# Silu'd tiles written in phase order, seven convolution eviction buffers, three block weight buffers, and one queue for the copies into the convolution's blocks, in an eight-core hybrid decoder step

## The chip, the cores and the metric

The kernel runs on all 8 cores of one Trainium2 chip. Every core runs the same program on its own data: one prompt of 2048 tokens and 16 sample sequences of 4 tokens, with all weights. The cores exchange nothing. The time is device microseconds of the slowest core, from the first to the last instruction and what lies around it. A core has five engines with a queue of instructions each: TensorE (PE), VectorE (DVE), ScalarE (ACT), GpSimd (POOL) and SyncE (SP, which here only issues DMAs). POOL issues DMAs too. They are ordered by semaphores alone.

## The reference

```python
for layer in range(4):
    if layer % 2 == 0:
        xp, hp, _ = pool_gate_layer(xp, ...)       # causal pooling || chunked spatial gating
    else:                                          # layers 1 and 3: Conformer convolution
        h = rmsnorm(x, g_norm)
        z = h @ w_pw1                              # (B, L, 2048)
        glu = z[..., :1024] * jax.nn.sigmoid(z[..., 1024:])
        c, new_hist = causal_dwconv(glu, hist, w_dw, b_dw)     # depthwise, width 31
        c = jax.nn.silu(layernorm(c, ln_g, ln_b))
        x = x + c @ w_pw2
    x = sqrelu_ffn(x, norm_ffn[layer], w1, w2)     # x + square(relu(rmsnorm(x) @ w1)) @ w2
y = rmsnorm(x, norm_final)
```

The same is done for the sample tokens, with the last 30 rows of the convolution's input read from a state. `d_model` is 1024, the MLP's width 4096. Inputs are f32; the kernel multiplies in bf16 and sums in f32.

## The kernel before

Activations `X` lie as 8 chunks of 128 channels by 2112 tokens, f32, in SBUF for the whole run; `A` holds a bf16 matrix of the same shape. Tokens are handled in five tiles: four of 512 (t = 0 to 3) and one of 64 sample tokens (t = 4). `ring` has four pages of 16 KB a partition for weights; in a convolution layer, after the first projection, all four pages together are `Dv`, the f32 result of the convolution.

A matmul group is 8 matmuls of 128x128 by 128x512 into one of the 8 PSUM banks (line 631). The order of work on every engine is written out by hand as a Python program per engine; every wait is a semaphore count, and a wait blocks all that stands behind it on that engine. A bank that is taken again waits for the one who read it last.

What matters here is the convolution layer (layers 1 and 3), `pe_c`, `act_c`, `dve_c`, `pool_c`, `sp_c`:

1. *First projection and gate.* For each tile and chunk c, two groups, a sigmoid on ACT and a product on DVE (line 1335), which writes `stage` in phases: token 8s+q goes to place (q, s), so that 8 phases q of 256 tokens each lie apart.
2. *Shuffle.* For each of 64 blocks (16 channels by 8 phases are 128 partitions), one DMA copies 64 KB from `stage` to `gluP`. SP issues five of each chunk's eight (line 583), POOL three, as soon as that chunk's last gate is done. SP then writes a small state, `ncp` (line 434), from the tile `gl`.
3. *Convolution.* Block blk needs five 128x128 weight matrices, which DVE builds into `dgs` (line 1350, two buffers); PE does five matmuls of 256 columns (line 830) and five of 16 for the sample (line 833), two blocks to a bank, three banks in turn. ACT evicts each block with its bias to one of NEV = 5 buffers `evs` (line 1051). SP copies the buffer into `Dv` (line 444: 128 KB, 128 partitions to 16). `evs` lies on the bytes of `gl`, so the first five evictions wait until `ncp` has landed.
4. *Sums.* When the eight blocks of chunk c have landed in `Dv` (`conv_landed`), DVE copies tiles 0 and 1 of it to bf16 (line 1358), ACT squares them (line 1042), and PE adds both up over channels with a matrix of 1/1024 (lines 809 and 812). In DVE's order these copies stand after block 8c+11's turn, that is between the builds of blocks 8c+12 and 8c+13.
5. *Layer norm, Silu, second projection.* For each tile, DVE takes the variance, subtracts the mean (line 1391) and multiplies by the root (line 1398), four chunks at a time; ACT does logarithm, exponential and then Silu (line 1075) into `A`. `Dv` is in phases and Silu's output view turns it back to token order: `oct_` writes bf16 elements 16 bytes apart. PE multiplies by `pw2` into PSUM, and DVE adds to `X` (line 1165). The sums of tiles 2 and 3 stand between the groups of tile 0.
6. *MLP.* Four quarters; `hidden` and `outer` alternate over tiles. Where a norm of the next tile is due, DVE adds each of the 8 chunks of `outer` and then applies the norm to one chunk (line 1153); PE's next `hidden` waits for the eighth.

Of the kernel before, what the change touches and what calls it, by code (L numbers as in the profile page):

```python
# [22 lines left out]
ND = 5  # L23
HALO = 4
GC = HALO + SEQ // 8
NEV = 5
NSH = 5
# [70 lines left out]
def write_program(tables):  # L98
# [44 lines left out]
    def signal(name):  # L143
# [10 lines left out]
    d_sh = [[signal("d_sh%d_%d" % (c, j)) for j in range(2)] for c in range(8)]  # L154
# [12 lines left out]
        signal(n) for n in ("sigm", "stgs", "convw", "convsq", "meansq", "silued", "clog", "croot"))  # L167

# [17 lines left out]
    eps_t = sb("eps_t", [128, 1])  # L186

    n_rt, s_rt = sb("n_rt", [128, 512]), sb("s_rt", [128, NS])
    WORKB = 41728
# [42 lines left out]
    hs_s = wview(26624, [8, NS], BF16)  # L232
# [3 lines left out]
    sgs = [wview(27648 + 2048 * j, [512], F32) for j in range(2)]  # L236
    stg_s = wview(31744, [8, 4, NSEQ], BF16)
    gl = wview(33792, [8, NS], F32)
    csv = wview(26624, [NB, NSEQ], F32)
    evs = [wview(30720 + 1024 * j, [256], F32) for j in range(NEV)]  # L240
    sqb = [wview(35840 + 1024 * j, [512], BF16) for j in range(2)]
    cvb = [n_rt[:, 256 * j:256 * j + 256].bitcast(BF16) for j in range(2)]
    dgs = [wview(37888 + 1280 * j, [ND, 128], BF16) for j in range(2)]
    wPs = [wview(40448 + 640 * j, [8, ND * 8], BF16) for j in range(2)]
# [144 lines left out]
    def sp_ab_params(l):  # L389
        i = l // 2  # L390
        if l > 0:
            SP.wait_ge(*csum.at(("p", l - 1, 3, 7)))
# [25 lines left out]
    def sp_c(l):  # L418
# [11 lines left out]
        for c in range(8):  # L430
            shuffle_in(SP, 0, l, c, 0, NSH)
# [3 lines left out]
        for blk in range(NB):  # L435
# [3 lines left out]
            if blk == 32:  # L439
                for cc in range(8):  # L440
                    SP.wait_ge(*d_sh[cc][0].at((l, NSH - 1)))
                    SP.wait_ge(*d_sh[cc][1].at((l, 7)))
# [92 lines left out]
    def pool_ws(l):  # L535
        i = l // 2
        if l > 0:
            POOL.wait_ge(*csum.at(("p", l - 1, 3, 7)))
# [3 lines left out]
    def pool_ab(l):  # L542
        if l > 0:
            POOL.wait_ge(*csum.at(("p", l - 1, 3, 7)))
# [34 lines left out]
    def shuffle_in(eng, j, l, c, i0, i1):  # L579

        eng.wait_ge(*glu.at((l, 3, c)))
        for i in range(i0, i1):
            eng.e.dma_start(out=gluP[:, 8 * c + i, HALO:GC], in_=stage[16 * i:16 * i + 16, c, :, :]
                            ).then_inc(*d_sh[c][j].up((l, i), 16))
# [4 lines left out]
    def pool_c(l):  # L589
# [188 lines left out]
    def pe_c(l):  # L778
# [24 lines left out]
        def sums(c, pair):  # L803
            for t in pair:
                if c == 0:
                    pe_take(("lm", l, t), cnorm, (l, t, 1, "mean"), ps_mean(t))
# [11 lines left out]
        for blk in range(NB):  # L818
            c = blk // 8
            if blk % 8 == 0:  # L820
                PE.wait_ge(*d_sh[c][0].at((l, NSH - 1)))
                PE.wait_ge(*d_sh[c][1].at((l, 7)))
# [5 lines left out]
            dg = dgs[blk % 2]  # L828
# [7 lines left out]
            if blk % 8 == 5 and c:  # L836
                sums(c - 1, (0, 1))
        sums(7, (0, 1))

        def group(t, o, b):  # L840
            pe_take(("p", l, t, o), xnew, ("p", l, t, o), b)
            mm8(psum[:, b, :], lambda k: pw2[:, k, o * 128:(o + 1) * 128],
                lambda k: Av[:, k, 512 * t:512 * t + 512]).then_inc(*csum.up(("p", l, t, o)))

        PE.wait_ge(*d_pw2.at(l))
        PE.wait_ge(*silued.at((l, 0, 7)))
# [3 lines left out]
        PE.wait_ge(*silued.at((l, 1, 7)))  # L850
# [3 lines left out]
        pe_norm(("f", l, 0))  # L854
        b = pe_take(("ls", l), cstat, (l, "s", "sub"))
        PE.wait_ge(*cvcopy.at((l, "s")))
        PE.wait_ge(*convsq.at((l, "s")))
        for x, src in ((0, cvb_s), (1, sqb_s)):
            for c in range(8):
# [699 lines left out]
```

## Time and profile before

| | us |
|---|---|
| median of the 3 runs shown (3219.24, 3244.81, 3005.8) | 3219.24 |
| the profiled execution | 3001.8 |
| its span, slowest core | 3000.5 |
| the eight cores' spans | 2989.6 to 3000.5 |
| TensorE busy in the span | 2680.3 (89%) |
| VectorE, ScalarE, GpSimd busy | 1467.0, 943.3, 207.6 |
| mean granted TensorE clock (share of 2.4 GHz), by core | 0.952 to 0.954 |

The page cuts the span into 40 slices of 75 us. TensorE is 90% busy or more in nearly all of them; it falls to tenths 6, 7, 4, 6 in the slices from 750 to 1125 us and to 5, 4, 6, 8 from 2250 us, where the two convolution layers lie. In a row of the trace, a time is from the span's start; what stands in brackets is how long the engine was idle before it and who released it.

### The profile page before, as it was taken

To read this page: it belongs to the slowest core of one execution; us is meant where nothing else is said; L and a number is where in the kernel's file an instruction comes from. 1 tells how busy PE (TensorE), PEld (TensorE's weight loads), DVE (VectorE), ACT (ScalarE), POOL (GpSimd) and SP (SyncE) were. 2 spreads that over 40 slices of the span, in tenths; PEclk is the share of its full clock that TensorE was granted. 3 is DMA by queue.
4 is the path that set the end of the run, shared out by engine and by line. 5 is a ranking of instruction groups with operands and counts; after the bars stand their busy time and mean duration, and the time that the engine had idled before them with its cause. 6 is when DMAs were issued, how large, how long until landed. Compare 5 with 4: busy or idle time off the path is not lost.

```text
span 3000.5 us, 41700 instructions; the slowest of 8 cores (2989.6 to 3000.5 us)
## 1 busy us (share of the span) xinstructions
PE 2680.3 (89%) x15375; PEld 1285.2 (43%) x15375; DVE 1467.0 (49%) x2266; ACT 943.3 (31%) x1284; POOL 207.6 (7%) x251
## 2 busy tenths in 40 slices
PE   4999999999674699999999999999995468999997
PEld 2444444444351334444444444444443323444443
DVE  4875434353235554343577554444442555543446
ACT  3432112123238731111334322112332594211122
POOL 2320000000100000000032100000001000000000
PEclk9999999999877899999999999999998689999998
DMA  9153421302650523123030711312217307023003
GB/s 203 28 77 49 57 29 29 57 1 22 109 94 8 88 38 57 13 45 45 3 54 8 118 28 30 57 21 36 17 31 122 62 2 112 8 50 52 6 1 116
DMA packets 169669, 148.57 MB, mean 50 GB/s; under 512 B 66720, under 2 KB 134688, under 8 KB 169376
## 3 DMA queue, kind: packets, MB, share of 16 engines
q0 software_dynamic: 87536, 97.36, 22.4%
q1 hardware_dynamic: 81936, 48.55, 7.8%
q8 instruction: 128, 2.10, 0.3%
q14 instruction: 69, 0.57, 0.1%
HBM read 204.11 MB, written 14.15 MB: 73 GB/s over the span
## 4 chain that ended last, share of the span: by engine, by line
PE 80%; DVE 5%; ACT 5%; DMA 5%; issue 3%; SPq 1%; DVEq 0%; POOL 0%; ACTq 0%; POOLq 0%
PE psum L631 77%; ACT A L1075 4%; DMA ring<-work 2%; PE psum L830 1%; DMA ncp<-work 1%; DMA work<-wsTs 1%; DVE A L1144 1%; DVE A L1153 1%; PE psum L812 1%; PE psum L809 1%; ACT work L919 0%; DVE X L1153 0%; DVE X L1165 0%; ACT work L1051 0%; SPq L444 0%
## 5 line engine op out<-in xcount | busy, mean ns | idle before, releaser
L631 PE MATMUL psum<-A,ring 128*128 128x512 bf16 (+1 forms) x6400 | 1173.4, 344 | 29.0 <-DVE A L1153 20.8
L631 PE MATMUL psum<-work,ring 128*128 128x512 bf16 (+1 forms) x6400 | 1156.3, 342 | 2.5 <-DVE work L1153 2.5
L631 PEld LDWEIGHTS psum<-A,ring 128*128 128x128 bf16 x6400 | 540.9, 98 | 642.7 <-issue 52.4
L631 PEld LDWEIGHTS psum<-work,ring 128*128 128x128 bf16 x6400 | 538.8, 98 | 606.5 <-issue 3.4
L919 ACT ACTIVATE work<-psum 128x512 f32<-128x512 f32 x528 | 315.0, 597 | 1461.5 <-PE psum L631 1452.9
L1165 DVE TENSOR_TENSOR X<-psum,X 128x512 f32<-128x512 f32 x660 | 452.4, 690 | 456.1 <-PE psum L631 455.7
L1189 DVE TENSOR_TENSOR work<-psum,work 128x512 bf16<-128x512 f32 x528 | 362.5, 691 | 576.2 <-ACT work L919 575.9
L631 PE MATMUL psum<-A,work 128*128 128x512 bf16 (+1 forms) x640 | 134.3, 372 | 99.8 <-ACT A L1075 85.4
L830 PE MATMUL psum<-A,work 128*128 128x256 bf16 x640 | 105.8, 307 | 87.0 <-DVE work L1350 47.7
L1075 ACT ACTIVATE A<-ring,pcols_sb 128x512 bf16<-128x512 f32 x64 | 153.5, 2745 | 0.1
L1153 DVE SCALAR_TENSOR_TENSOR A<-X,pcols_sb,n_rt 128x512 bf16<-128x512 f32 x192 | 142.9, 756 | 7.9 <-ACT n_rt L904 7.9
L454 POOL DMA_DIRECT2D ring<-ffn_w x48 | 42.2, 885 | 1313.1 <-PE psum L631 1009.8
L631 PEld LDWEIGHTS psum<-A,work 128*128 128x128 bf16 x640 | 56.9, 104 | 173.1 <-issue 125.8
L891 ACT ACTIVATE A<-X 128x2048 bf16<-128x2048 f32 (+1 forms) x63 | 109.2, 1761 | 42.0 <-DMA X<-xT 30.8
L1335 DVE TENSOR_TENSOR ring<-psum,work 128x512 bf16<-128x512 f32 x64 | 44.2, 691 | 138.8 <-PE psum L631 118.1
L1350 DVE TENSOR_TENSOR work<-blk_sb,work 128x640 bf16<-128x640 bf16 x128 | 61.4, 490 | 98.7 <-PE psum L833 97.9
L830 PEld LDWEIGHTS psum<-A,work 128*128 128x128 bf16 x640 | 60.6, 107 | 108.4 <-issue 93.4
L1051 ACT ACTIVATE work<-psum,pcols_sb 128x256 f32<-128x256 f32 x128 | 55.3, 472 | 142.9 <-PE psum L833 79.0
L1144 DVE TENSOR_TENSOR A<-A 128x2048 bf16<-128x2048 bf16 (+5 forms) x105 | 78.6, 750 | 28.1 <-ACT A L891 20.4
L631 PE MATMUL psum<-ring,A 128*128 128x512 bf16 (+1 forms) x272 | 66.5, 405 | 19.3 <-DVE A L1153 13.3
L1027 ACT ACTIVATE work<-psum 128x512 f32<-128x512 f32 x66 | 39.3, 596 | 139.7 <-PE psum L631 134.9
L572 POOL TENSOR_TENSOR work<-work 128x526 f32<-128x526 f32 (+7 forms) x70 | 74.2, 1059 | 14.7 <-ACT work L993 6.4
(111 smaller groups left out, 993.8 us busy)
## 6 DMA issues: line engine op xcount, KB each, us to landing
ring<-ffn_w POOLq DMA_DIRECT2D x32, 1024.0 KB, 16.7
ring<-ffn_w POOLq DMA_DIRECT2D x16, 2048.0 KB, 19.9
ring<-work SPq DMA_DIRECT2D x128, 128.0 KB, 3.9
ring<-c_w_pw POOLq DMA_DIRECT2D x4, 2048.0 KB, 16.3
yT<-X SPq DMA_DIRECT2D x8, 1024.0 KB, 4.2
ring<-ab_w_in POOLq DMA_DIRECT2D x6, 1024.0 KB, 15.0
X<-xT SPq DMA_DIRECT2D x3, 2048.0 KB, 23.7
A<-ring SPq DMA_DIRECT2D x80, 64.0 KB, 2.5
```

The source lines that it names most:

```text
L572: POOL.e.tensor_tensor(out=sl(dst, lo, L), in0=sl(cur, lo, L), in1=sl(cur, lo - sh, L - sh), op=ALU.add).then_inc(*summed.up((l, T, g, ste ...
L631: ins = PE.e.matmul(out, lhsT=lhs(k), rhs=rhs(k), start=(k == 0), stop=(k == 7), skip_group_check=True)
L830: PE.e.matmul(psum[:, b, 256 * (blk % 2):256 * (blk % 2) + 256], lhsT=dg[:, d, :], rhs=gluP[:, blk, HALO - d:GC - d], start=(d == 0), stop ...
L891: ACT.e.activation(out=norm_dst(key)[:, lo:hi, :], in_=X[:, lo:hi, t.x0:t.x0 + t.n], func=AF.Square).then_inc(*squared.up(key + (hi,)))
L919: ACT.e.activation(out=rbs[n % 2], in_=psum[:, banks.of["h", l, q, ti, j], :], func=AF.Relu).then_inc(*relued.up((l, q, ti, j)))
L1051: ACT.e.activation(out=evs[blk % NEV], in_=psum[:, banks.of["cv", l, blk // 2], 256 * (blk % 2):256 * (blk % 2) + 256], func=AF.Identity, ...
L1075: ACT.e.activation(out=oct_(Av[:, c, 512 * t:512 * t + 512]), in_=cv(c, t), func=AF.Silu, scale=pc(PC_CLG + 8 * i + c), bias=pc(PC_CLB + 8 ...
L1144: DVE.e.tensor_tensor(out=sq[:, 0:w, :], in0=sq[:, 0:w, :], in1=sq[:, w:2 * w, :], op=ALU.add).then_inc(*added.up(key + (w,) if w > 1 else ...
L1153: DVE.e.scalar_tensor_tensor(out=out, in0=x, scalar=pc(norm_gain(key) + c), in1=r, op0=ALU.mult, op1=ALU.mult).then_inc(*normed.up(key + ( ...
L1165: DVE.e.tensor_tensor(out=x, in0=ps, in1=x, op=ALU.add).then_inc(*xnew.up(key))
L1189: DVE.e.tensor_tensor(out=hb[:, j, :] if ti < 4 else hb[:, :, :NS], in0=psum[:, banks.of["h", l, q, ti, j], :] if ti < 4 else smp(psum[:, ...
L1350: DVE.e.tensor_tensor(out=dgs[blk % 2].rearrange("p d (c r) -> p d c r", r=8), in0=blk8[:].unsqueeze(1).to_broadcast([128, ND, 16, 8]), in ...
```

## The change

- `silu` writes `A` through `by8` rather than `oct_`: consecutive elements, tokens in phase order. The second projection's result is therefore in phase order, and `dve_add` for it reads PSUM through a view that turns it back (for the sample tile too).
- NEV goes from 5 to 7. Buffers 3 to 6 lie on the end of `pw2`, so `pw2` is loaded in two parts: chunks 0 to 5 at once, 6 and 7 when the last block has landed. `gl` moves away from `evs`: the first evictions now wait for the last gate product, and `sample_in` on DVE takes over the wait for `ncp` and the sample's copies.
- `dgs` goes from 2 to 3 buffers; DVE builds two blocks ahead.
- All 64 shuffle copies are issued by SP.
- The copies and squares of chunk c now stand at block 8c+15 on DVE and ACT (before: 8c+11), and PE's sums after block 8c+17 (before: 8c+13).
- The norm's two passes work on two chunks at a time (eight instructions a tile, each half as long), interleaved for tile 0. Roots of tile 0 and 1 are taken one after the other; two tiny activations load the tables of logarithm and Silu ahead of need.
- PE's order at the end of a convolution layer is tile 2, tile 3, sample (before: 2, sample, 3), tile by tile with waits per chunk in the first group; the sample's statistics stand between groups of tile 2. ACT, DVE follow. The loads of the next even layer wait for the sample's group now.
- Where a norm of the next tile is applied between additions (MLP and even layers), `dve_apply` stands ahead of `dve_add`.

```diff
-NEV = 5
-NSH = 5
+NEV = 7
...
-    evs = [wview(30720 + 1024 * j, [256], F32) for j in range(NEV)]
+    evs = [wview(off + 1024 * j, [256], F32) for off, n in ((30720, 3), (12288, 4)) for j in range(n)]
-    dgs = [wview(37888 + 1280 * j, [ND, 128], BF16) for j in range(2)]
+    dgs = [wview(35840 + 1280 * j, [ND, 128], BF16) for j in range(3)]
...
         for c in range(8):
-            shuffle_in(SP, 0, l, c, 0, NSH)
+            shuffle_in(l, c)
...
-        for c in range(8):
-            shuffle_in(POOL, 1, l, c, NSH, 8)
         POOL.wait_ge(*cacc.at((l, 3, 7)))
-        POOL.e.dma_start(out=pw2, in_=w_pw2_d[i].rearrange("(kc p) n -> p kc n", p=128)).then_inc(*d_pw2.up(l, 16))
+        POOL.e.dma_start(out=pw2[:, 0:6, :], in_=pw2_v[:, 0:6, :]).then_inc(*d_pw2.up((l, 0), 16))
         for c in range(2, 8):
             POOL.wait_ge(*built.at((l, 8 * c - 9)))
             load_wP(l, c)
+        conv_landed(POOL, l, NB - 1)
+        POOL.e.dma_start(out=pw2[:, 6:8, :], in_=pw2_v[:, 6:8, :]).then_inc(*d_pw2.up((l, 1), 16))
...
-            if blk % 8 == 5 and c:
-                sums(c - 1, (0, 1))
+            if blk % 8 == 1 and c > 1:
+                sums(c - 2, (0, 1))
+        sums(6, (0, 1))
         sums(7, (0, 1))
...
             else:
-                ACT.wait_ge(*d_gl.at((l, "p")))
-                ACT.wait_ge(*d_shs.at(l))
+                ACT.wait_ge(*glu.at((l, "new", 7)))
...
-            ACT.e.activation(out=oct_(Av[:, c, 512 * t:512 * t + 512]), in_=cv(c, t), func=AF.Silu,
+            ACT.e.activation(out=by8(Av[:, c, 512 * t:512 * t + 512]), in_=cv(c, t), func=AF.Silu,
...
+        if sig is csum:
+            q = 8 if ti < 4 else 4
+            x = x.rearrange("p (s q) -> p s q", q=q) if ti < 4 else x.rearrange("p c (s q) -> p c s q", q=q)
+            ps = ps.rearrange("p (q s) -> p s q", q=q) if ti < 4 else ps.rearrange("p c (q s) -> p c s q", q=q)
         DVE.e.tensor_tensor(out=x, in0=ps, in1=x, op=ALU.add).then_inc(*xnew.up(key))
...
-                dve_add(oacc, ("o", l, q, ti, o), ti)
                 if key:
                     dve_apply(key, o)
+                dve_add(oacc, ("o", l, q, ti, o), ti)
...
-            if blk >= 2:
-                DVE.wait_ge(*conv.at((l, blk - 2)))
+            if blk >= 3:
+                DVE.wait_ge(*conv.at((l, blk - 3)))
...
-            if blk % 8 == 3 and blk > 8:
+            if blk % 8 == 7 and blk > 8:
                 conv_landed(DVE, l, blk // 8 * 8 - 1)
                 copies(blk // 8 - 1, (0, 1))
...
-        def four(g, t):
-            return Dv[:, 4 * g:4 * g + 4, :, 64 * t:64 * t + 64]
+        def two(g, t):
+            return Dv[:, 2 * g:2 * g + 2, :, 64 * t:64 * t + 64]
```

SP's queue in a convolution layer, from the shuffle to the copies into `Dv`, before:

```order
L583 DMA A<-ring 128x1x256 x40
L434 DMA ncp<-work 1024x1x32
L444 DMA ring<-work 16x8x256 x64
```

and now:

```order
L582 DMA A<-ring 128x1x256 x64
L434 DMA ncp<-work 1024x1x32
L443 DMA ring<-work 16x8x256 x64
```

The 24 copies that stood on POOL now stand ahead of `ncp` and of every copy into `Dv`.

ScalarE from the last block's squares to the first Silu of tile 1, before (L1042 squares, L1063 the mean's square, L1068 and L1071 the root, L1075 Silu):

```order
L1042 ACTIVATE work<-ring 128x512 x2
L1063 ACTIVATE work<-psum 128x512 x2
L1068 ACTIVATE work<-work,eps_t 128x512 x2
L1071 ACTIVATE work<-work 128x512 x2
L1075 ACTIVATE A<-ring,pcols_sb 128x8x64 x8
```

and now (L1046 squares, L1085 a table's load, L1066 the mean's square, L1071 and L1074 the root, L1078 Silu):

```order
L1046 ACTIVATE work<-ring 128x512 x4
L1085 ACTIVATE warm<-eps_t 128x1
L1066 ACTIVATE work<-psum 128x512
L1071 ACTIVATE work<-work,eps_t 128x512
L1074 ACTIVATE work<-work 128x512
L1066 ACTIVATE work<-psum 128x512
L1071 ACTIVATE work<-work,eps_t 128x512
L1074 ACTIVATE work<-work 128x512
L1085 ACTIVATE warm<-eps_t 128x1
L1078 ACTIVATE A<-ring,pcols_sb 128x512 x8
```

The whole root of tile 1 stands ahead of tile 0's first Silu, as it did, but its variance now comes from a later place on DVE, and Silu's output is one run of 512 elements instead of 8 by 64.

VectorE from the last block's copies to the norm of tile 1, before (L1384 variance, L1391 minus the mean, L1398 times the root, L1363 the sample's result):

```order
L1384 TENSOR_TENSOR work<-psum,work 128x512 x2
L1391 TENSOR_TENSOR ring<-ring,psum 128x32x64 x2
L1398 TENSOR_TENSOR ring<-ring,work 128x32x64 x2
L1363 TENSOR_TENSOR work<-psum,pcols_sb 128x512
L1391 TENSOR_TENSOR ring<-ring,psum 128x32x64 x2
L1398 TENSOR_TENSOR ring<-ring,work 128x32x64 x2
```

and now (L1403, L1410, L1417, L1381):

```order
L1403 TENSOR_TENSOR work<-psum,work 128x512
L1410 TENSOR_TENSOR ring<-ring,psum 128x16x64 x2
L1417 TENSOR_TENSOR ring<-ring,work 128x16x64
L1410 TENSOR_TENSOR ring<-ring,psum 128x16x64
L1417 TENSOR_TENSOR ring<-ring,work 128x16x64
L1410 TENSOR_TENSOR ring<-ring,psum 128x16x64
L1417 TENSOR_TENSOR ring<-ring,work 128x16x64 x2
L1403 TENSOR_TENSOR work<-psum,work 128x512
L1381 TENSOR_TENSOR work<-psum,pcols_sb 128x512
L1410 TENSOR_TENSOR ring<-ring,psum 128x16x64 x4
L1417 TENSOR_TENSOR ring<-ring,work 128x16x64 x4
```

The variance of tile 1 moved behind all eight passes of tile 0.

## Rows read from the trace of the kernel before

**Rows 1.** TensorE's waits over the span: total us, times, longest us

```profile
PE psum L631 <- ACT A L1075: 85.4, 6, 28.4
PE psum L830 <- DVE work L1350: 47.7, 16, 6.2
...
PE psum L631 <- DVE A L1153: 34.1, 16, 7.2
PE psum L830 <- ACT work L1051: 33.3, 2, 17.1
```

**Rows 2.** Busy time by stretch: length, PE, PEld, DVE, ACT, POOL, PEclk, DMA share, GB/s

```profile
812.00:908.00 96.00, 64.74 (x612) 46.63 (x612) 32.99 (x73) 36.97 (x81) 2.64 (x5) 0.78 0.57 93
816.00:824.00 8.00, 3.16 (x46) 2.68 (x44) 1.48 (x3) 2.91 (x8) 0.00 (x0) 0.91 1.12 125
```

**Rows 3.** SP's timeline, layer 1: start us, elapsed us, line, count

```profile
739.63 16.11 SPq L428 DMA_DIRECT2D work<-work  x25
766.23 27.36 SPq L583 DMA_DIRECT2D A<-ring  x40
```

**Rows 4.** DMA issues of layer 1's head and of line 444: KB each, us to landing

```profile
work<-c_w_pw POOLq DMA_DIRECT2D x1, 2048.0 KB, 18.3
...
ncp<-work SPq DMA_DIRECT2D x1, 128.0 KB, 17.7
...
L444 SPq DMA_DIRECT2D ring<-work x64: 547/558/642, 812.1 to 901.9; - x64
...
DMA to landing us min/median/max: 3.0/3.9/5.8
```

**Rows 5.** TensorE's timeline in the convolution, fast and slow blocks

```profile
866.20 0.71 PE L830 MATMUL psum<-A,work 128*128 128x256 bf16 x5
...
866.87 0.71 PE L830 MATMUL psum<-A,work 128*128 128x256 bf16 x5
...
871.41 1.23 PE L830 MATMUL psum<-A,work 128*128 128x256 bf16 x5 [2.83 <-DVE work L1350]
```

**Rows 6.** Timeline from the last landing to the MLP, layer 1

```profile
905.64 0.76 DVE L1358 CAST n_rt<-ring 128x512 bf16<-128x512 f32 x2 [8.56 <-DMA ring<-work]
...
909.21 1.28 ACT L1068 ACT_TABLE_LOAD   x1 [0.44 <-DVE work L1384]
909.65 4.48 DVE L1391 TENSOR_TENSOR ring<-ring,psum 128x2048 f32<-128x2048 f32 x2
910.51 1.34 ACT L1068 ACTIVATE work<-work,eps_t 128x512 f32<-128x512 f32 x2
...
917.70 18.55 ACT L1075 ACTIVATE A<-ring,pcols_sb 128x512 bf16<-128x512 f32 x8
...
936.50 3.57 PE L631 MATMUL psum<-A,work 128*128 128x512 bf16 x8 [28.42 <-ACT A L1075]
...
1040.59 13.98 PE L631 MATMUL psum<-A,ring 128*128 128x512 bf16 x64
```

**Rows 7.** Groups of instructions from 908 to 1060 us, by form: busy, mean ns

```profile
L1075 ACT ACTIVATE A<-ring,pcols_sb 128x512 bf16<-128x512 f32 x32 | 76.7, 2751 | 0.0
...
L1042 ACT ACTIVATE work<-ring 128x512 bf16<-128x512 f32 x16 | 11.3, 752 | 1.5 <-PE psum L812 1.5
...
L891 ACT ACTIVATE A<-X 128x2048 bf16<-128x2048 f32 x4 | 7.4, 1906 | 0.0
...
L1108 ACT ACTIVATE A<-work,pcols_sb 128x64 bf16<-128x64 f32 x8 | 2.9, 519 | 0.0
```

**Rows 8.** The page's groups: two VectorE operations on PSUM

```profile
L1165 DVE TENSOR_TENSOR X<-psum,X 128x512 f32<-128x512 f32 x660 | 452.4, 690 | 456.1 <-PE psum L631 455.7
...
L1335 DVE TENSOR_TENSOR ring<-psum,work 128x512 bf16<-128x512 f32 x64 | 44.2, 691 | 138.8 <-PE psum L631 118.1
```

**Rows 9.** TensorE's timeline in the MLP of layer 1

```profile
1089.06 12.25 PE L631 MATMUL psum<-A,ring 128*128 128x512 bf16 x56 [1.60 <-DVE A L1153]
...
1148.47 2.03 PE L631 MATMUL psum<-A,ring 128*128 128x64 bf16 x64 [1.14 <-DVE A L1153]
```

More of the change, by code:

```diff
@@ L153, in write_program @@
     d_wP = [signal("d_wP%d" % j) for j in range(2)]
-    d_sh = [[signal("d_sh%d_%d" % (c, j)) for j in range(2)] for c in range(8)]
+    d_sh = [signal("d_sh%d" % c) for c in range(8)]
     d_ev = [signal("d_ev%d" % j) for j in range(NEV)]
@@ L577, in pool_ab, with shuffle_in @@
                 POOL.e.tensor_copy(a_ext[:, :, 0:15], a_ext[:, :, 512:527]).then_inc(*halo.up((l, T + 1)))
[L579 to L584, printed above, removed]
+    def shuffle_in(l, c):
+        SP.wait_ge(*glu.at((l, 3, c)))
+        for i in range(8):
+            SP.e.dma_start(out=gluP[:, 8 * c + i, HALO:GC], in_=stage[16 * i:16 * i + 16, c, :, :]
+                            ).then_inc(*d_sh[c].up((l, i), 16))
     def load_wP(l, c):
@@ L805, in sums @@
                 if c == 0:
[L806 removed]
+                    pe_take(("lm", l, t), cnorm, (l, t, 3, "mean"), ps_mean(t))
                     pe_take(("lq", l, t), cstat, (l, t), ps_sq(t))
@@ L835, in pe_c, with group @@
             ins.then_inc(*conv.up((l, blk)))
-            if blk % 8 == 5 and c:
-                sums(c - 1, (0, 1))
+            if blk % 8 == 1 and c > 1:
+                sums(c - 2, (0, 1))
+        sums(6, (0, 1))
         sums(7, (0, 1))
[L840 to L846, printed above, removed]
+        def group(t, o, b=None):
+            b = pe_take(("p", l, t, o), xnew, ("p", l, t, o), b)
+            for k in range(8):
+                if o == 0:
+                    PE.wait_ge(*silued.at((l, t, k)))
+                    PE.wait_ge(*d_pw2.at((l, k // 6)))
+                ins = PE.e.matmul(psum[:, b, :], lhsT=pw2[:, k, o * 128:(o + 1) * 128],
+                                  rhs=Av[:, k, 512 * t:512 * t + 512], start=(k == 0), stop=(k == 7), skip_group_check=True)
+            ins.then_inc(*csum.up(("p", l, t, o)))
         for o in range(8):
@@ L1087, in act_c @@
         mean_square(3)
+        roots((2, 3))
+        for c in range(8):
+            silu(2, c)
         ACT.wait_ge(*d_sos.at(l))
@@ L1091, in act_c @@
         act_squares(("f", l, 0), 1)
-        roots((2, 3))
-        for c in range(8):
-            silu(2, c)
         for c in range(8):
@@ L1405, in dve_c @@
         variance(0)
-        variance(1)
         minus_mean(0, 0)
@@ L1409, in dve_c @@
         times_root(0, 0)
+        minus_mean(0, 2)
         times_root(0, 1)
+        minus_mean(0, 3)
+        times_root(0, 2)
+        times_root(0, 3)
+        variance(1)
         sample_in(1)
-        minus_mean(1, 0)
-        minus_mean(1, 1)
-        times_root(1, 0)
-        times_root(1, 1)
+        for g in range(4):
+            minus_mean(1, g)
+        for g in range(4):
+            times_root(1, g)
         for o in range(8):
@@ L1446, in dve_c @@
                             ).then_inc(*cnorm.up((l, "s")))
+        dve_add_chunks(("f", l, 1))
         for o in range(8):
-            add(2, o)
             dve_apply(("f", l, 0), o)
-        dve_add_chunks(("f", l, 1))
+            add(3, o)
         add(4, 7)
-        for o in range(8):
-            add(3, o)
     pe_program()
```

125 lines of the change are left out of this document (67 added, 58 removed).

## The prediction, made before the changed kernel had run

> **What bounds the kernel now.** I read TensorE's waits first, since the page has it busy for 89% of the span. The reader is to see four of them [rows 1]: 85.4 us for Silu, 47.7 us for the convolution's block weights, 33.3 us for the first evictions, 34.1 us for norms. The first three all lie in the two convolution layers, half in each, so I follow layer 1 and double.
>
> *Convolution, 812 to 908 us.* TensorE is busy 64.7 of 96 us, VectorE 33, ScalarE 37 [rows 2]: no engine is full. The wait for weights is a wait for landings in disguise: the builds stand on VectorE behind copies that wait until a chunk has landed in `Dv`, as the 8.56 us before the last copies show [rows 6].
>
> *Head.* ScalarE's first eviction waits for `ncp`, which took 17.7 us to land because the 18.3 us load of `pw2` ran beside it [rows 4]. TensorE, six blocks ahead at most, waited too.
>
> *Norm and Silu, 905 to 1041 us.* TensorE stands 28.4 us before its first projection group, while ScalarE does 8 Silus in 18.55 us [rows 6]. A Silu takes 2751 ns; squaring the same input view into a contiguous buffer takes 752 ns [rows 7]. The sample's Silu, 64 elements with the same kind of scattered bf16 output, takes 519 ns [rows 7]. So it is the output's stride that costs, about 5 ns an element ((2751 - 519)/448), not the function.
>
> **The change, part by part.** Times with a plus are from the last landing in `Dv`, which was at about 905.4 us (the copies that wait for it start at 905.64) [rows 6].
>
> *Head and convolution.* `ncp` no longer holds evictions. But SP now issues 64 shuffle copies where it issued 40. Back to back it needs 0.644 us each (16.11/25) and started at 766.23 [rows 3]: 41 us, to 807.4, where it was done at 793.6. `ncp` and every copy into `Dv` stand behind that, so the first of these is issued near 808.2 instead of 812.1 [rows 4]. `ncp` is on the same queue ahead of it; what that costs is between nothing and its 17.7 us [rows 4]. Since a quarter less of `pw2` is loaded here, and earlier, I take 2 to 3 us. The first landing comes at about 814, where it was 812.1 plus some 3.4. **The head gives about 1.5 us**, not the 17.7 us of the wait.
>
> Then the pace. With the copies queued, between 816 and 824 us, they moved 125 GB/s at a DMA share above 1 [rows 2]: 131,072 bytes in 1.05 us. TensorE needs 0.67 us a block (866.87 - 866.20) [rows 5] and 0.88 us for four sums (12.25/56 each) [rows 9] every eight blocks, that is 0.78 us a block. SP needs about 0.65. So with seven buffers, which cover the 3.0 to 3.9 us to landing [rows 4], the copies themselves set the pace: 8.4 us for eight blocks against 11.7 now (93.3 us from 812.1 to the landing at 905.4, over 64 blocks). The copies and squares of a chunk now wait with eight blocks in hand, and a third weight buffer lets builds run past them. TensorE still stops some 2 us in eight blocks. A block at half clock takes 1.23 us for its first five matmuls instead of 0.71 [rows 5], which is slower than a copy; the mean clock here was 0.78 [rows 2]. I add 3 us a layer for that. Last landing: 814 + 63 x 1.05 + 3 = 883. **Gain 22 us a layer**; bounds 28 (no clock loss, landing from 811) and 0 (TensorE at half clock most of the time keeps the old pace).
>
> The rate is weighed against a rule. The Trainium skill (SBUF — State Buffer, "Door 1: The DMA port swizzle") says that DMA bandwidth depends on how many of SBUF's 16 ports the partitions reach, 435 GB/s over all; 16 neighbouring partitions, as in a copy into `Dv`, reach four. By that an estimate is 109 GB/s, 1.2 us a copy, 10 us more a layer and 2901 us in all. The row's 125 GB/s is of the same kind and somewhat better, so the row is used.
>
> *Norm and Silu.* A Silu is priced at 0.75 us, like the squares [rows 7]; below by the 0.6 us that a pass of 512 elements takes without any wait, above by its old 2.75. A pass over two chunks costs 1.12 us (4.48/4) [rows 6]; logarithm or exponential 0.67 (1.34/2), a table load 1.28 [rows 6].
> - Passes start at +4.5 (before +4.3). Eight passes and tile 1's variance (0.69, as an addition [rows 8]) take VectorE to +14.2. ScalarE's root of tile 1 stands ahead of Silu: two operations and a table, +17. Silus to +23, followed by TensorE chunk by chunk: its first group ends at +23 (before +34.7).
> - Tile 1's passes end at +24; the copies for tiles 2 and 3 come next. Eight times a group and four sums, 12 matmuls of 0.219 us [rows 9], are 21 us. ScalarE's share per step falls from 4.3 us (two squares, one Silu) to 2.3, so that TensorE, not ScalarE, sets this stretch: to +46.
> - Tile 1's groups: 14 us, to +60. Meanwhile VectorE does two variances, eight passes, eight additions (16 us), ScalarE tile 2's Silus to +63.
> - Tile 2 from +63, tile 3 after it with Silus long done: 28 us, plus 1 or 2 for a bank that waits for an addition: +92. This is where the 16 Silus in a row went.
> - At the end something else is late: VectorE does not start norm and additions of tile 3 before the squares of the next norm, which ScalarE does after the sample's Silus (two of 1.9 us [rows 7]), near +89. Eight times 0.69 + 0.75 back to back, some 10 us, put the norm at +100. The MLP begins there.
> - Half clock after each stop: 4 us. MLP at +104 where it was +135.2 (1040.59) [rows 6]. **Gain 31 us a layer**, bounds 20 and 38.
>
> The additions of this projection read PSUM at a stride of 256 bytes now. The gate's product reads PSUM at 32 bytes and takes 691 ns, an ordinary addition 690 [rows 8], so I cost it at nothing. The last quarter of `pw2` is loaded after the last landing; a quarter of 18.3 us [rows 4] is hidden under the 17 us before the first Silu. The first MLP weights are issued after Silu of tile 3, some 30 us ahead of need as before.
>
> *Norms ahead of additions.* TensorE waits 1.60 us for the eighth norm seven times, and 1.14 us four times with the sample's [rows 9]: 15.8 us of the 34.1 [rows 1]. The last norm stands behind the last addition there. In the new order it is done while the last group runs. **Gain 15 us** in all; bounds 8 and 16. The rest of the 34.1 is at the start and in other places and stays.
>
> **Sum.** 3001.8 - 2 x (22 + 31) - 15 = 2881 us. This stands against the profiled execution. Of the three runs shown the lowest, 3005.8, agrees with it; the median, 3219.24, is 7% above it, and I forecast for executions like the profiled one.
>
> **Rivals.**
> - *The convolution keeps its pace* (0.14). TensorE's stops now come at the sums and may hold its clock at half; eight blocks then need 11 us. For it: mean clock 0.78. Against it: the stop shrinks. Without the 22 us: 2925.
> - *The copies are not the bound* (0.08): with wider spread in flight they go faster and TensorE's 0.78 us a block rules. Landing at 864, 19 us earlier a layer: 2843. Against it: 125 GB/s whenever copies queue.
> - *Silu stays long* (0.07), because its input in `Dv` costs, not its output. Only the earlier start would remain, and the squares put between tiles 2 and 3 take it back: 3001.8 - 44 - 16 = 2942. Against it: the squares read the same view at 752 ns.
> - *The stride moves to VectorE* (0.05): an addition from PSUM at 256 bytes costs what a scattered write does. The Trainium skill, same page and section, gives PSUM lines of 8 bytes and says that non-contiguous patterns there slow matmuls; by that rule the additions might suffer, and the 691 ns at 32 bytes disagree. At a Silu's 2.75 us, 2.06 more, 32 additions a layer less 9 us of slack in the first tile (eight steps of 2.6 us, of which copies and addition now fill 1.45) cost 57 us: 2994. At the sample Silu's price (519/64 = 8.1 ns an element, 4.15 us) 102 us a layer: 3084, slower than before. It turns at 2.87 us an addition.
> - *As forecast* (0.66); its own range is 2860 to 2905.
>
> **How the numbers follow.** A difference under 2%, 60 us, can't be told from no change. The forecast, the first two rivals and a little of the third lie below 2942: 0.90 faster. Most of the third and the cheap form of the fourth are within 2%: 0.08. The dear form is slower: 0.02. A range from 2848 to 2930 takes in the forecast, the first rival and part of the second, and leaves out about 0.17.
>
> **What would show it.** Silu near 0.7 us; VectorE's additions still 0.69; landings 1.05 us apart and a DMA share near 1 from 814 to 883; SP issuing shuffles until 807 while evictions already stand ready; the first projection group about 17 us after the last landing; 1.60 us waits gone from the MLP. Wrong: landings further apart, or TensorE's clock near half through the convolution; additions over 1 us; MLP weights landing after the MLP could start.

## The result, and the profile after

| us | before | changed |
|---|---|---|
| runs of the comparison | 3219.24, 3244.81, 3005.8, 3003.68 | 2887.08, 2884.55, 3021.08, 3103.43 |
| median of the four | 3112.52 | 2954.08 |
| profiled execution (span) | 3001.8 (3000.5) | 2887.08 (2886.0) |

The changed kernel is faster: ratio 0.9604, 95% interval 0.9563 to 0.9646. Some executions of any kernel here have the four cores of one die at a lower clock (in 3103.43 at 0.88 to 0.89, the other die at 0.97), and every ratio, always to the kernel before, and every comparison below are made from the others. Of those, the changed kernel's stand at 2884.55 and 2887.08, 3.6 and 6.1 us above the predicted 2881. The median, 2954.08, is outside the predicted range all the same.

TensorE's waits over the span of the changed kernel (total us, times, longest us) answer to [rows 1]. Lines have moved: the block matmuls of L830 are L829 now, the last projection's groups, formerly L631 too, are L846, Silu is L1078, and the norm that L631 waits for is L1164:

```profile
PE psum L829 <- ACT work L1054: 37.3, 3, 20.0
PE psum L846 <- ACT A L1078: 33.2, 12, 15.1
PE psum L631 <- DVE A L1164: 25.5, 7, 7.2
PE psum L809 <- DVE n_rt L1374: 20.5, 11, 5.2
PE psum L812 <- ACT work L1046: 10.6, 10, 1.7
```

Silu's 85.4 us are down to 33.2. The 47.7 us for block weights are down to 2.9; the waits for copies of landed chunks grew from 11.3 to 20.5 us, those for their squares from 5.7 to 10.6. The first evictions cost 37.3 us where they cost 33.3. Norms cost 25.5 in 7 waits where it was 34.1 in 16: the waits of 1.60 and 1.14 us of [rows 9] are no longer there, but two new ones of 4.50 and 4.48 us stand at the start of the MLPs that follow a convolution layer.

SP's timeline in layer 1 (start us, elapsed us, line, count), to compare with [rows 3, 4], and the single shuffle issues (shortest, median and longest ns):

```profile
763.86 47.55 SPq L582 DMA_DIRECT2D A<-ring  x64
811.51 0.62 SPq L434 DMA_DIRECT2D ncp<-work  x1
812.28 68.29 SPq L443 DMA_DIRECT2D ring<-work  x64
```

```profile
L582 SPq DMA_DIRECT2D A<-ring x64: 544/601/3295, 763.9 to 810.8; - x64
```

The 64 shuffles keep SP busy for 47.55 us, 0.743 each on average, a single one up to 3.3 us. The first copy into `Dv` is issued 48.4 us after the first shuffle (before: 812.1 - 766.23 = 45.9); in layer 3 it is 45.2 (before 45.1). After that copies leave every 1.07 us (68.29/64) where it was 1.40 (812.1 to 901.9).

The same stretch by windows (length, PE, PEld, DVE, ACT, POOL, PEclk, DMA share, GB/s) and by DMA issues (KB each, median us to landing), to compare with [rows 2, 4]:

```profile
812.00:886.00 74.00, 50.65 (x548) 38.45 (x548) 28.69 (x65) 33.00 (x72) 2.64 (x5) 0.85 1.05 123
820.00:828.00 8.00, 5.71 (x63) 4.23 (x61) 2.98 (x8) 4.24 (x9) 0.00 (x0) 0.90 1.23 127
```

```profile
ring<-work SPq DMA_DIRECT2D x64, 128.0 KB, 6.6
...
work<-c_w_pw POOLq DMA_DIRECT2D x1, 1536.0 KB, 16.1
...
ncp<-work SPq DMA_DIRECT2D x1, 128.0 KB, 3.0
```

The DMA share (the time that packets took, over the time of 16 engines) is 1.05 on average, where it was 0.57; of nine stretches of 8 us from 812 on, one has 0.59 and the others 0.99 to 1.23. A copy takes 6.6 us to land where it took 3.9: the copies queue, at 123 GB/s, and they look like the bound now, which is tested below.

From the last landing to the MLP, layer 1, against [rows 6], and the groups against [rows 7, 8]:

```profile
885.92 0.76 DVE L1374 CAST n_rt<-ring 128x512 bf16<-128x512 f32 x2 [6.41 <-DMA ring<-work]
...
902.46 5.74 ACT L1078 ACTIVATE A<-ring,pcols_sb 128x512 bf16<-128x512 f32 x8
...
903.50 4.01 PE L846 MATMUL psum<-A,work 128*128 128x512 bf16 x6 [15.14 <-ACT A L1078]
...
974.32 2.55 DVE L1155 TENSOR_TENSOR A<-A 128x2048 bf16<-128x2048 bf16 x3 [7.83 <-ACT A L895]
...
978.28 3.29 PE L631 MATMUL psum<-A,work 128*128 128x64 bf16 x64 [2.97 <-DVE X L1181]
...
986.50 16.82 PE L631 MATMUL psum<-A,ring 128*128 128x512 bf16 x64 [4.50 <-DVE A L1164]
```

```profile
L1181 DVE TENSOR_TENSOR X<-psum,X 128x512 f32<-128x512 f32 x27 | 17.9, 685 | 9.9 <-PE psum L846 9.9
```

Eight Silus take 5.74 us where they took 18.55. TensorE begins 17.6 us after the last landing, chunk by chunk, and the MLP 100.6 us after it (before 134.9). The 27 additions of this projection between 905 and 980 us take 685 ns each although they read PSUM at 256 bytes; all 660 additions of this form in the kernel take 689.

Two stages tell where the time went. "Convolution" is from SP's first shuffle to VectorE's first cast after the last landing; "tail" from that cast to the MLP's first matmul. Both are differences of start times in the profiled execution, on its slowest core (core 1 in the run of Silu alone). The time is the median of the executions compared.

| kernel | time us | convolution, layers 1 and 3 | tail, layers 1 and 3 |
|---|---|---|---|
| before | 3002.0 | 139.4, 136.8 | 134.9, 134.7 |
| changed | 2885.8 | 122.1, 117.5 | 100.6, 100.6 |
| before, Silu alone | 2928.7 | 134.3, 137.7 | 96.7, 96.6 |
| changed, Silu undone | 2957.7 | 118.9, 114.9 | 139.3, 139.3 |
| before, norm first | 2983.1 | 133.4, 139.9 | 134.8, 134.7 |
| changed, buffers undone | 2885.3 | 119.8, 117.2 | 100.1, 100.7 |
| changed, place undone | 2899.6 | 126.8, 125.3 | 100.1, 100.1 |
| changed, both undone | 2917.7 | 135.8, 134.9 | 100.6, 100.4 |
| changed, shuffles split | 2855.7 | 106.2, 105.5 | 100.0, 101.3 |
| changed, wide copies | 2849.4 | 102.5, 101.3 | 100.3, 100.0 |
| changed, every eighth partition | 2848.6 | 101.3, 100.4 | 100.3, 100.6 |
| changed, norm of tile 3 first | 2862.4 | 118.9, 117.0 | 93.5, 93.8 |
| split and norm of tile 3 | 2841.0 | 106.7, 103.0 | 94.5, 94.1 |
| all three | 2820.0 | 96.0, 95.6 | 92.9, 94.2 |

Convolution stages of one kernel differ by up to 6.5 us between its two layers; tails by under 1.5. Of the 114.5 us between the two spans, 36.6 lie in the convolutions, 68.4 in the tails, and 9.5 in the rest.

### The profile page after: what moved, and what is told of

The parts are those of the page before. It is cut to its first block, busy times and chain, and to the rows that moved or that the text cites. A ratio compares the mean times of both kernels' runs of the same rounds, so it can differ in the third digit from the quotient of the medians.

```text
span 2886.0 us, 41835 instructions; the slowest of 8 cores (2871.6 to 2886.0 us)
## 1 busy us (share of the span) xinstructions
PE 2662.6 (92%) x15375; PEld 1278.7 (44%) x15375; DVE 1463.9 (51%) x2298; ACT 841.1 (29%) x1288; POOL 184.9 (6%) x205
## 4 chain that ended last, share of the span: by engine, by line
PE 78%; DVE 7%; DMA 5%; issue 3%; SPq 3%; ACT 3%; DVEq 0%; POOL 0%; ACTq 0%; POOLq 0%
PE psum L631 75%; DMA ring<-work 3%; SPq L582 3%; DVE A L1155 1%; DMA work<-wsTs 1%; PE psum L846 1%; DVE A L1164 1%; DVE X L1181 1%; DVE ring L1417 1%; PE psum L829 1%; ACT A L895 1%; ACT work L923 0%; DVE X L1164 0%; DVE ring L1410 0%; PE psum L812 0%
## 5 line engine op out<-in xcount | busy, mean ns | idle before, releaser
L631 PE MATMUL psum<-A,ring 128*128 128x512 bf16 (+1 forms) x6400 | 1180.4, 345 | 22.4 <-DVE A L1164 14.0
L631 PE MATMUL psum<-work,ring 128*128 128x512 bf16 (+1 forms) x6400 | 1156.3, 342 | 2.5 <-DVE work L1164 2.5
L631 PEld LDWEIGHTS psum<-A,ring 128*128 128x128 bf16 x6400 | 542.5, 99 | 640.5 <-issue 53.5
L631 PEld LDWEIGHTS psum<-work,ring 128*128 128x128 bf16 x6400 | 539.0, 98 | 606.3 <-issue 3.4
L846 PE MATMUL psum<-A,work 128*128 128x512 bf16 x512 | 123.4, 391 | 34.4 <-ACT A L1078 33.2
L1164 DVE SCALAR_TENSOR_TENSOR A<-X,pcols_sb,n_rt 128x512 bf16<-128x512 f32 x192 | 142.3, 753 | 13.5 <-ACT n_rt L908 13.5
L829 PE MATMUL psum<-A,work 128*128 128x256 bf16 x640 | 98.2, 295 | 47.4 <-ACT work L1054 37.3
L846 PEld LDWEIGHTS psum<-A,work 128*128 128x128 bf16 x512 | 50.5, 99 | 105.0 <-issue 50.7
L829 PEld LDWEIGHTS psum<-A,work 128*128 128x128 bf16 x640 | 57.1, 103 | 59.5 <-issue 50.1
L631 PE MATMUL psum<-ring,A 128*128 128x512 bf16 (+1 forms) x272 | 65.6, 401 | 17.5 <-DVE A L1164 11.5
L1031 ACT ACTIVATE work<-psum 128x512 f32<-128x512 f32 x66 | 39.3, 595 | 139.4 <-PE psum L631 134.6
L627 PE MATMUL psum<-A,ones_b 128*128 128x512 bf16 (+1 forms) x35 | 12.9, 372 | 44.2 <-DVE A L1155 44.1
```

Source lines behind the costliest of these rows:

```text
L631: ins = PE.e.matmul(out, lhsT=lhs(k), rhs=rhs(k), start=(k == 0), stop=(k == 7), skip_group_check=True)
L829: PE.e.matmul(psum[:, b, 256 * (blk % 2):256 * (blk % 2) + 256], lhsT=dg[:, d, :], rhs=gluP[:, blk, HALO - d:GC - d], start=(d == 0), stop ...
L846: ins = PE.e.matmul(psum[:, b, :], lhsT=pw2[:, k, o * 128:(o + 1) * 128], rhs=Av[:, k, 512 * t:512 * t + 512], start=(k == 0), stop=(k == ...
L1164: DVE.e.scalar_tensor_tensor(out=out, in0=x, scalar=pc(norm_gain(key) + c), in1=r, op0=ALU.mult, op1=ALU.mult).then_inc(*normed.up(key + ( ...
```

## The experiments

### Silu alone, and Silu undone

The kernel before, with Silu's write pattern and the addition's read pattern of the change and nothing else of it (the sample's likewise):

```diff
-            ACT.e.activation(out=oct_(Av[:, c, 512 * t:512 * t + 512]), in_=cv(c, t), func=AF.Silu,
+            ACT.e.activation(out=by8(Av[:, c, 512 * t:512 * t + 512]), in_=cv(c, t), func=AF.Silu,
...
+        if sig is csum:
+            q = 8 if ti < 4 else 4
+            x = x.rearrange("p (s q) -> p s q", q=q) if ti < 4 else x.rearrange("p c (s q) -> p c s q", q=q)
+            ps = ps.rearrange("p (q s) -> p s q", q=q) if ti < 4 else ps.rearrange("p c (q s) -> p c s q", q=q)
```

> The kernel before with the Silu part alone: Silu writes runs of 64 instead of elements 16 bytes apart, and the additions of this projection read PSUM at 256 bytes. Orders, buffers and copies are those of before. The theory of the forecast: a Silu falls from 2.75 us to about 0.72, the additions stay at 0.69. The 28 us stop ahead of the first projection group holds 8 Silus; 8 x 2.0 = 16 us of it go, and the 16 Silus in a row between tile 1 and tile 3 give some 15 more, if their length alone was the limit: 25 to 31 us a layer, 2942 to 2952 us against a profiled 3002. The rival: most of the gain needs the new order (Silu of tile 2 ahead of the squares, groups that start chunk by chunk), and the additions of the old order come late; then 10 us a layer or less, 2982 or more.

The opposite edit was made to the changed kernel.

> The changed kernel with the Silu part undone: Silu writes elements 16 bytes apart again and the additions read PSUM in order; order, buffers and copies stay changed. Theory: a Silu is back at 2.75 us; TensorE's first projection group then ends some 16 us later and tiles 2 and 3 wait for Silus again, 25 to 30 us a layer, 2935 to 2947 us against the 2887 of the changed kernel. Rival: the new order alone hides the long Silus behind groups, and no more than 10 us a layer come back, under 2907.

Measured: 2928.7 us (2926.94 to 2948.57), ratio 0.9771 [0.9735, 0.9807], and 2957.7 us, ratio 0.9856 [0.9835, 0.9877]. The timeline of Silu alone, layer 1:

```profile
915.13 5.75 ACT L1075 ACTIVATE A<-ring,pcols_sb 128x512 bf16<-128x512 f32 x8
...
921.13 3.43 PE L631 MATMUL psum<-A,work 128*128 128x512 bf16 x8 [15.62 <-ACT A L1075]
...
999.80 13.98 PE L631 MATMUL psum<-A,ring 128*128 128x512 bf16 x64
```

The group of Silus with the new order and the old pattern:

```profile
L1078 ACT ACTIVATE A<-ring,pcols_sb 128x512 bf16<-128x512 f32 x64 | 154.1, 2732 | 0.0
```

The pattern alone takes 38 us off each tail (134.9 to 96.7), more than the whole change does; put back into the new order it costs 39. So the old order, with short Silus, gives a shorter tail than the new one by 4 us. Both differences came out above the theory's upper end. The new order of tiles is not what made the tail short: tile 0's groups do start on the first Silu, but something at the end gives that back (below, norm of tile 3). What the halved norm passes, the early table loads and the order of tiles are worth one by one wasn't tried.

### Norm ahead of the addition, alone

```diff
-                dve_add(oacc, ("o", l, q, ti, o), ti)
                 if key:
                     dve_apply(key, o)
+                dve_add(oacc, ("o", l, q, ti, o), ti)
```

(and the same in the loop of the even layers)

> The kernel before with one edit: in the MLP and in the even layers VectorE applies the norm ahead of the addition of the same step. Theory: the waits of 1.60 us (seven) and 1.14 us (four) leave TensorE's list, 15 to 16 us in all, about 2986 us against 3002. Rival: the addition that is now last in the step keeps a PSUM bank longer, TensorE waits for banks instead, and the time stays at 3000 or above.

Measured: 2983.1 us, ratio 0.9937 [0.9921, 0.9952], so 18.9 us. TensorE's wait:

```profile
PE psum L631 <- DVE A L1153: 18.3, 5, 7.2
```

Against [rows 1] that is 15.8 us and 11 waits less, the very sum of the prediction, and no new wait for banks appears. The other 3 us are in the table: the two convolution stages are 2.9 us shorter together, which is less than what those of one kernel differ by, so it need not be the edit.

### What gave the convolution its pace: buffers, place, or both

On the changed kernel, five buffers for blocks and two for weights; then VectorE's copies, ScalarE's squares and TensorE's sums of a chunk put back to their old place; then both:

```diff
-NEV = 7
+NEV = 5
...
-            dg = dgs[blk % 3]
+            dg = dgs[blk % 2]
...
```

```diff
-            if blk % 8 == 7 and blk > 8:
+            if blk % 8 == 3 and blk > 8:
...
-            if blk % 8 == 1 and c > 1:
-                sums(c - 2, (0, 1))
-        sums(6, (0, 1))
+            if blk % 8 == 5 and c:
+                sums(c - 1, (0, 1))
```

> The changed kernel with five buffers for convolved blocks and two for block weights, as before; the place of the copies and squares in the order (a quarter later) and all other edits stay. Theory of the forecast: the buffers cover the 3 to 6 us from issue to landing; with five, landings come further apart than 1.06 us, and the convolution gives back a large part of its 20 us a layer: 2910 to 2927. Rival: the pace came from the later place of the copies and squares, which held builds and evictions up in the old order; then the landings stay within 0.1 us of 1.06, and the time within 6 us a layer of 2887.

> The changed kernel with the copies, squares and sums of a landed chunk put back to where they stood, after the fourth block of the next chunk instead of after the eighth (sums after its sixth block); seven buffers, three weight buffers and all else stay. With five buffers the convolution had not lost a microsecond. Theory: the place is what gave the 18 us a layer of the convolution, because builds on VectorE and evictions on ScalarE no longer stand behind landings that have 6 us to go; undone, the last landing comes 12 to 18 us later a layer, 2911 to 2923 us against 2887. Rival: evictions that no longer wait for the state copy gave it, and the place does nothing: 2893 or less.

> The changed kernel with both undone that were undone apart before: five buffers for convolved blocks and two for weights, and the copies, squares and sums after the fourth block. Left of the convolution's change are then the one queue for shuffles and the evictions that don't wait for the state copy. Alone, the buffers had cost nothing and the place 6 us a layer. Theory: the two replace each other, each lets builds and evictions run past a landing; without both the last landing comes 134 to 139 us after the first shuffle as in the kernel before, where the changed kernel has 120: 2915 to 2927 us. Rival: the evictions that stand ready at the start are what gave the rest; then it stays at 126 us and 2895 to 2903.

Measured: 2885.3 us, ratio 0.9635 [0.9581, 0.9689]; 2899.6 us, ratio 0.9659 [0.9642, 0.9676]; and 2917.7 us. The first has the rival's outcome, the second lies between theory and rival, the third has the theory's. TensorE's waits with both undone, and with the place alone undone:

```profile
PE psum L829 <- DVE work L1365: 42.1, 17, 4.7
```

```profile
PE psum L812 <- ACT work L1045: 21.5, 6, 5.7
PE psum L812 <- DVE n_rt L1373: 18.8, 8, 4.3
```

Undoing the buffers alone costs nothing, the place alone 14 us, both together 32. So the later place does all of it without the buffers, and the buffers do 18 of the 32 us without the place. With both undone the old wait for weights is back, 42.1 us in 17 waits against 47.7 in 16 [rows 1], and the stage is back at 135.8 and 134.9 us. With the place alone undone, waits for weights stay at 2.9 us and TensorE waits at the sums instead. Whether it is the blocks' buffers or the weights' that stand in wasn't tried.

### What sets 1.07 us a copy

The same bytes into all 128 partitions. This kernel leaves the channels in other rows than the norm and the projection expect, so it times the copies and computes something else:

```diff
-            SP.e.dma_start(out=Dv[16 * ii:16 * ii + 16, c, :, :], in_=evs[blk % NEV])
+            SP.e.dma_start(out=Dv[:, c, ii, :], in_=evs[blk % NEV])
```

Then into 16 partitions as now, but every eighth, with the sample's copies and the last projection's weight rows, gain and offset in the same order:

```diff
-            SP.e.dma_start(out=Dv[16 * ii:16 * ii + 16, c, :, :], in_=evs[blk % NEV])
+            SP.e.dma_start(out=Dv[ii:128:8, c, :, :], in_=evs[blk % NEV])
```

> The changed kernel with each copy of a convolved block spread over all 128 partitions of its chunk instead of 16, the same bytes; the convolution's channels land in the wrong rows, so norm, Silu and projection there work on permuted data at the same cost. It asks what sets 1.06 us a copy. Theory of the rule on ports: 16 partitions reach a quarter of the ports; with all of them a copy falls under TensorE's 0.78 us a block, and the last landing comes 15 to 19 us earlier a layer: 2849 to 2857 us against 2887. Rival, that something else of the copy (its descriptors, the read side, or the engines' time for the same packets) sets it: landings stay 1.0 to 1.1 us apart and the time within 6 us of 2887.

> The changed kernel with each convolved block still copied into 16 partitions, 8 KB for each, but into every eighth partition of the 128 instead of 16 neighbours; the last projection's weight rows, gain and offset lie in the same new order, so that the result stays that of the reference. It tells apart what made the wide copies of the run before last fast. Theory: neighbouring partitions share a few ports, so spread ones are as fast as all 128: a copy lands in 2 to 3 us instead of 6.4, landings keep TensorE's pace, 2845 to 2857 us against 2887. Rival: what counts is how many partitions take the bytes (8 KB each instead of 1 KB); then landings stay 1.06 us apart and the time at 2881 or more.

Measured: 2849.4 and 2848.6 us. The copies' DMA row, wide, and then with every eighth partition, and the window of the latter:

```profile
ring<-work SPq DMA_DIRECT2D x64, 128.0 KB, 2.2
```

```profile
ring<-work SPq DMA_DIRECT2D x64, 128.0 KB, 3.1
```

```profile
812.00:862.00 50.00, 45.63 (x545) 35.94 (x545) 28.74 (x64) 30.33 (x70) 2.64 (x5) 0.92 0.67 163
```

The same 16 partitions' worth of 8 KB each lands in 3.1 us instead of 6.6 when the partitions are spread, at 163 GB/s with a DMA share of 0.67 instead of 123 at 1.05. TensorE is then busy 45.63 of 50 us and sets the pace. So it is which partitions take the bytes, not how many, and it costs the changed kernel 37 us. This agrees with the rule of the Trainium skill (SBUF — State Buffer, "Door 1: The DMA port swizzle") on neighbouring partitions that share ports; by the table there every eighth partition reaches eight of the 16 ports where 16 neighbours reach four.

### Shuffles by two queues

The split of the kernel before, put back: five shuffles of a chunk by SP, three by GpSimd, ahead of its load of `pw2`.

```diff
+NSH = 5
...
-            shuffle_in(l, c)
+            shuffle_in(SP, 0, l, c, 0, NSH)
...
+        for c in range(8):
+            shuffle_in(POOL, 1, l, c, NSH, 8)
```

> The changed kernel with the shuffle copies of each chunk issued by two queues as before: five by SyncE, three by GpSimd, ahead of the load of the last projection weights. Theory of the forecast's head: SyncE's 64 issues at 0.74 us set the start of the copies into the convolved chunks; with 40 they end some 15 us earlier, evictions stand ready, and the last landing comes 8 to 12 us earlier a layer: 2863 to 2871 us against 2887. Rival: the copies are late because the DMA engines are full (share 0.96 from 790 to 812 us), or because GpSimd's copies and the weights behind them then collide with the blocks' copies; the landing moves by under 3 us, 2881 or more. The Trainium skill (DMA: Bandwidth & Descriptors, Issuing engines are not separate DMA queues) speaks for the rival.

Measured: 2855.7 us, 30 less than the changed kernel and more than the theory had. SP's timeline:

```profile
763.64 27.38 SPq L584 DMA_DIRECT2D A<-ring  x40
791.11 0.62 SPq L435 DMA_DIRECT2D ncp<-work  x1
791.88 72.62 SPq L445 DMA_DIRECT2D ring<-work  x64
```

The first copy into `Dv` leaves 28.2 us after the first shuffle instead of 48.4, and the convolution is 12 to 16 us shorter a layer. That it is less than 20 is likely because GpSimd's weights, the state copy and the first blocks now share the DMA engines: the state copy takes 14.0 us to land where it took 3.0. So "all copies issued by SyncE alone" is the part of the change that loses time. The Trainium skill (DMA: Bandwidth & Descriptors, "Issuing engines are not separate DMA queues") says that issuing from several engines only saves time on the sequencer and calls that usually small. Here an issue took 0.60 us at the median against 2.4 us to landing, and 64 of them in a row were what the first blocks waited for: 24 fewer are 20 us.

### Norm of tile 3 ahead of the next norm's sums

```diff
-        dve_add_chunks(("f", l, 1))
         for o in range(8):
             dve_apply(("f", l, 0), o)
             add(3, o)
+        dve_add_chunks(("f", l, 1))
         add(4, 7)
```

> The changed kernel with one edit: in the last stage of the convolution layers VectorE adds and normalises tile 3 before it turns to the sums of the next norm's second half, which wait for ScalarE's squares. Theory: the start of the MLP, 101 us after the last landing, falls by about 6 us a layer, 2875 us against 2887. Rival: the norm's sums are late in turn and the MLP waits for them in its second tile, or it is ScalarE's squares that all wait for anyway; within 3 us of 2887.

Measured: 2862.4 us, 23 less than the changed kernel, twice what was expected. The MLP's start in its timeline, its first 6 us by windows, and the first 6 us in the changed kernel:

```profile
977.12 13.97 PE L631 MATMUL psum<-A,ring 128*128 128x512 bf16 x63 [2.34 <-DVE A L1155]
```

```profile
977.00:983.00 6.00, 5.88 (x28) 2.73 (x29) 1.40 (x3) 3.78 (x6) 0.00 (x0) 1.00 0.93 140
```

```profile
986.00:992.00 6.00, 5.50 (x13) 1.90 (x14) 2.24 (x4) 1.81 (x2) 0.00 (x0) 0.50 1.02 189
```

The tail is 7 us shorter, which leaves it 3 us under that of the old order with short Silus. Most of the rest is the clock: after its stops of 2.97 and 4.50 us the changed kernel starts the MLP at a granted clock of 0.50, the level of 1.2 GHz; this one, after 2.34 us, starts at 1.00. The first tile's 64 matmuls take 16.82 us in the changed kernel and 13.97 here (the trace has 63 of them): 2.8 us. Twice 7 and 2.8 make some 20 of the 23; the convolutions, 3.7 us shorter together and within their scatter, make up the rest.

### Together

> Both edits of the two runs before it in one kernel: the shuffles issued by two queues, and the norm of tile 3 ahead of the sums. If both theories hold, 20 us a layer at most, 2847 to 2860 us; if neither does, 2881 to 2887.

> Three edits on the changed kernel together: shuffles issued by two queues, the norm of tile 3 ahead of the sums, and blocks copied into every eighth partition. If the parts add up (28, 25 and 38 us), 2796 us. The theory gives a little less, since the first copies wait for the load of the projection weights in any case and TensorE's own 0.78 us a block then sets the pace: last landing some 85 us after the first shuffle instead of 105, 2795 to 2812 us. Rival: the copies of GpSimd's queue and the weights collide with the faster blocks and take back half: 2820 or more.

Measured: 2841.0 us for split and norm, 45 under the changed kernel where the parts add up to 53, and below the expected range; and 2820.0 us, ratio 0.9394 [0.9374, 0.9414], with every eighth partition as well. That is the fastest of all, 6% under the kernel before and 2.3% under the changed one, but 8 us above the theory's range and on the bound that the rival gave. TensorE's timeline at the head of its convolution, and its DMA issues there:

```profile
797.42 0.71 PE L834 MATMUL psum<-A,work 128*128 128x256 bf16 x5
...
809.62 1.22 PE L834 MATMUL psum<-A,work 128*128 128x256 bf16 x5 [11.37 <-ACT work L1059]
```

```profile
work<-c_w_pw POOLq DMA_DIRECT2D x1, 1536.0 KB, 16.0
...
ncp<-work SPq DMA_DIRECT2D x1, 128.0 KB, 15.5
```

TensorE still stops 11.37 us a layer until the first copies have landed, while the weights and the state copy take 16 us on the same DMA engines. The spread partitions do not help there, so they give 9 us a layer where they gave 19. A later load of these weights would be the next thing; it wasn't tried.

## Why the prediction was right or wrong, step by step

- **The step that failed: what the sum stands against.** "The median, 3219.24, is 7% above it, and I forecast for executions like the profiled one." Two of the three times shown were 7 to 8% above the profiled one, so it couldn't be taken for granted that the changed kernel's median would be like it, and no rival and no part of the 0.17 left out stood for that. Two of its four executions came at 3021.08 and 3103.43, and the median of the four, 2954.08, lies above 2930. A range for the median had to reach to 2881 x 3219/3002 = 3089 or so. What makes such executions longer stays open; the kernel before had them too (3219.24, 3244.81). With the other two the sum agrees to 6.1 us: 121 us were forecast, and the spans differ by 114.5.
- **Head, the term that was mis-sized.** "Back to back it needs 0.644 us each (16.11/25)" holds for most issues (0.60 us is the median, with some 0.04 to the next), but single ones of up to 3.3 us made the mean 0.743, and SP was done at 811.4 instead of 807.4; what holds those up isn't shown. The 27.36/40 = 0.684 of [rows 3] is no pitch of SP: there five shuffles a chunk wait for gate products that come 3.45 us apart. "The head gives about 1.5 us" had the wrong sign: counted from the first shuffle, the first copy leaves 2.5 us later than before in layer 1 and 0.2 in layer 3. That the split was worth 15 us a layer the other way stood nowhere in the sum.
- **Pace.** 1.05 us a copy was forecast and 1.07 measured, with a DMA share of 1.05: right. The estimate by the port rule, 1.2 us, was too slow, but its reason was the right one. The gain of 22 us a layer came out at 17.3 and 19.3, and the head's 4.0 and 1.7 us (1.5 and what it lost) are most of what is missing. The prediction counted the later place and the buffers as one; the runs show that the place would have done all of it, the buffers somewhat more than half.
- **Rivals of the convolution.** "The convolution keeps its pace" did not come: copies left every 1.07 us instead of 1.40, and the mean clock rose from 0.78 to 0.85. "The copies are not the bound" did not come either: they were the bound until their target was spread over the partitions. With that, TensorE's pace rules as the rival says, and 2849 us is near its 2843; wider spread in flight was not what it took.
- **Norm and Silu.** A Silu was forecast at 0.75 us and took 0.72 (5.74/8; 0.80 on average), additions at 256 bytes came free as forecast. The steps of the changed tail came close too, counted from VectorE's cast: first Silu at +16.5 (forecast +17), end of tile 0's first group +23.0 (+23), end of its last sums +44.8 (+46), end of tile 3's groups +89.4 (+92), MLP +100.6 (+100). The 4 us for half clock were 2.8, in the MLP's first tile. So the gain is 34.2 us a layer in the tail, 31.4 with the clock's part, for 31. What the sum leaves open is which part earns it: the run of Silu alone has 38 without the new order, and the order with long Silus loses 4. The step "VectorE does not start norm and additions of tile 3 before the squares of the next norm" was seen and priced into +100, and the run without it shows 7 us of tail and 2.8 of clock.
- **Norms ahead of additions.** 15 us forecast; the waits fell by 15.8 and the time by 18.9 when done alone. In the changed kernel the stretches outside the two stages gained 9.5: 15.8 less twice the 2.8 us at half clock, with which its MLPs begin after a convolution layer, is 10.2.
- **Stride moves to VectorE, Silu stays long.** Neither came: 685 ns and 0.72 us.

## What to carry to other kernels

Price a scattered write where it is made: one pattern of a 2-byte output was worth 73 us here, and it needed no new order. A queue that issues copies back to back is an engine with a pitch, so count its issues ahead of whatever waits behind them, take the pitch from issues that wait for nothing, and leave room for single long ones. Spread a copy's target over partitions far apart before buying buffers for it (here 37 us against none), and put work that feeds the next engine ahead of work that waits for a third one.

## What was not expected of the hardware

- 16 partitions next to each other took 128 KB in 6.6 us with copies queued behind each other; 16 partitions eight apart took the same bytes in 3.1 us, with 163 GB/s instead of 123 at two thirds of the DMA share.
- After a stop of 2.34 us TensorE's granted clock was 1.00 in the first 6 us of the MLP; after stops of 2.97 and 4.50 us, with 64 small matmuls between them, it was 0.50, and the first 64 matmuls took 16.82 us instead of 13.97.
- SP's issues of one and the same copy took 0.60 us at the median, but single ones up to 3.3 us, and runs of 64 lasted from 42.8 to 47.6 us in the kernels here.
